# Attention's transfers issued by ScalarE, a halved contraction for the first tiles, one weight split moved ahead of the middle norm

**Profiler page.** The page is one execution under the profiler, slowest core; times in us unless marked ns, Lnnn a source line. Parts: engine busy times, 40 slices in busy tenths (PEclk is TensorE's granted clock), DMA queues, the critical chain, the costliest instruction groups (busy, mean ns, idle before and its releaser), DMA issues.

```text
span 633.4 us, 13692 instructions; the slowest of 8 cores (627.0 to 633.4 us)
## 1 busy us (share of the span) xinstructions
PE 605.3 (96%) x5601; PEld 576.4 (91%) x5601; DVE 466.4 (74%) x798; ACT 370.9 (59%) x623; POOL 115.4 (18%) x181
## 2 busy tenths in 40 slices
PE   2999999999999999999999889999999999999994
PEld 2989999898998989999997668999999999999994
DVE  4887896969698695978587754877778777865432
ACT  4777555566755547484588664765655565554430
POOL 0070010101001010101013100233333333211122
PEclk9999999999999999999999999999999999999997
DMA  8923202121220212018894754746655565557601
GB/s 238 293 63 117 85 16 84 66 85 67 71 80 1 85 68 86 0 65 227 270 303 155 198 150 135 238 143 189 196 173 189 175 187 180 179 179 241 176 30 67
DMA packets 34535, 87.88 MB, mean 139 GB/s; under 512 B 8356, under 2 KB 12836, under 8 KB 33448
## 3 DMA queue, kind: packets, MB, share of 16 engines
q1 hardware_dynamic: 34328, 86.99, 44.5%
q10 hardware_dynamic: 144, 0.01, 0.0%
HBM read 77.45 MB, written 9.54 MB: 137 GB/s over the span
## 4 chain that ended last, share of the span: by engine, by line
PE 90%; DMA 3%; ACT 2%; issue 2%; DVE 1%; POOL 1%; POOLq 0%; SPq 0%; DVEq 0%; ACTq 0%
PE ps L1447 28%; PE ps L1449 27%; PE ps L1448 27%; DMA w_raw<-in_w 3%; PE ps L1654 2%; PE ps L1539 2%; PE ps L1628 2%; PE ps L1562 1%; DVE wv_lo L919 1%; PE ps L1662 1%; PE ps L1458 0%; ACT h_hi L658 0%; PE ps L1673 0%; ACT sq_first L665 0%; ACT xc L616 0%
## 5 line engine op out<-in xcount | busy, mean ns | idle before, releaser
L1447 PE MATMUL ps<-h_hi,w_hi 128*128 128x256 f32 (+1 forms) x512 | 145.6, 284 | 11.9 <-DVE w_lo L1075 11.9
L1447 PE MATMUL ps<-h_hi,s_hi 128*128 128x262 f32 (+1 forms) x512 | 146.6, 286 | 0.8 <-DVE ffr L1290 0.8
L1449 PE MATMUL ps<-h_hi,s_lo 128*128 128x262 f32 (+1 forms) x512 | 145.4, 284 | 0.0
L1448 PE MATMUL ps<-h_lo,s_hi 128*128 128x262 f32 (+1 forms) x512 | 145.3, 284 | 0.0
L1449 PE MATMUL ps<-h_hi,w_lo 128*128 128x256 f32 (+1 forms) x512 | 145.0, 283 | 0.0
L1448 PE MATMUL ps<-h_lo,w_hi 128*128 128x256 f32 (+1 forms) x512 | 144.6, 282 | 0.0
L923 DVE TENSOR_TENSOR s_lo<-w_raw,s_hi 128x1024 fp32r<-128x1024 f32 x88 | 108.0, 1231 | 22.5 <-ACT s_hi L559 22.4
L559 ACT ACTIVATE s_hi<-w_raw 128x1024 fp32r<-128x1024 f32 x88 | 92.1, 1050 | 31.8 <-PE ps L1449 24.0
L1447 PEld LDWEIGHTS ps<-h_hi,w_hi 128*128 128x128 f32 x512 | 97.6, 191 | 11.9 <-DVE w_lo L1075 11.9
L1447 PEld LDWEIGHTS ps<-h_hi,s_hi 128*128 128x128 f32 x512 | 96.8, 189 | 1.9 <-DVE ffr L1290 1.0
L1448 PEld LDWEIGHTS ps<-h_lo,w_hi 128*128 128x128 f32 x512 | 98.0, 191 | 0.0
(11 more groups left out here) (235 smaller groups left out, 1172.1 us busy)
## 6 DMA issues: line engine op xcount, KB each, us to landing
w_raw<-in_w SPq DMA_DIRECT2D x96, 512.0 KB, 4.1
xh<-in_x_past SPq DMA_DIRECT2D x6, 1024.0 KB, 5.3
keys_of_window<-rot SPq DMA_DIRECT2D x7, 512.0 KB, 3.1
values_of_window<-vst SPq DMA_DIRECT2D x14, 256.0 KB, 2.9
kf<-keys_of_window SPq DMA_DIRECT2D x5, 512.0 KB, 9.3
w_raw<-in_w SPq DMA_DIRECT2D x8, 256.0 KB, 4.7
rope<-in_rope_past SPq DMA_DIRECT2D x7, 256.0 KB, 3.6
ks<-in_cache_k SPq DMA_DIRECT2D x4, 448.0 KB, 7.6
```

The lines of the kernel that those rows point to most:

```text
L1447: e.matmul(out, st_hi, mv_hi, start=first, stop=False)
L1448: e.matmul(out, st_hi, mv_lo, start=False, stop=False)
L1449: return e.matmul(out, st_lo, mv_hi, start=False, stop=last)
```

**Timings so far.**

| | before |
|---|---|
| time, median of 3 (lowest to highest) | 635.71 us (634.37 to 636.45) |
| profiled execution, time | 635.15 us |
| its slowest core, span | 633.4 us |
| spans of the eight cores | 627.0 to 633.4 us |
| TensorE busy | 605.3 us (96%) |
| VectorE busy | 466.4 us (74%) |
| ScalarE busy | 370.9 us (59%) |
| GpSimd busy | 115.4 us (18%) |

**Reference program.**

```python
h = rmsnorm(x, g_mix)
xa, ga, q, k, v = split(h @ w_in)                       # 1024 -> 5 x 512
hs = rg_lru(causal_dwconv(xa, conv_a_w, conv_a_b), ...) # gates: block-diagonal 64x64
ya = hs * gelu(ga)
q, k = partial_rope(q), partial_rope(k)
# three (window, dilation) patterns: (128, 1), (512, 4), (2048, 16)
yb = combine_dilations(q, k, v)
x = x + concat[ya, yb] @ w_out                          # 1024 -> 1024
h = rmsnorm(x, g_ffn)                                   # the middle norm
uf = h @ w_ffn_gate                                     # 1024 -> 3072
x = x + (gelu(causal_dwconv3(uf)) * (h @ w_ffn_up)) @ w_ffn_down
y = rmsnorm(x, g_final)
```

**Change tried.** There are three parts.

1. In attention, the three weight tiles AT_OUT+1 to AT_OUT+3, the two masks and the four parts of x_own are issued by ScalarE from inside its loop over steps, after its exponentials, and no longer by SyncE. SyncE's waits on scores, masks, transposes and weighed values ahead of them are gone.
2. At the start, x's first chunk and the first three weight tiles are loaded in halves of the contraction. ScalarE and VectorE split them half by half, the squares are taken within each half, and TensorE runs the first half of three tiles and then their second half, in place of whole tiles in order. The gains move to the head of SyncE's queue. The first mean square comes ahead of tile 4 instead of tile 3.
3. The split of weight tile AT_GU+5 (`ahead(AT_GU + 1)`) comes ahead of the middle norm's square root on ScalarE and its reciprocal on VectorE, instead of inside the first feed-forward step.

```diff
+EARLY, MS0_T = 3, 4
@@ SyncE
-            e.dma_start(xh[:, khalf(0)], a["x_past"][0, :, khalf(0)]).then_inc(x0_loaded[0], 16)
-            e.dma_start(w_raw0[0][:], a["w0"][0]).then_inc(w00_loaded, 16)
-            e.dma_start(xh[:, khalf(1)], a["x_past"][0, :, khalf(1)]).then_inc(x0_loaded[1], 16)
-            for t in range(1, RAW0):
+            e.dma_start(gains[:], a["gains"]).then_inc(gains_loaded, 16)
+            for h in range(2):
+                e.dma_start(xh[:, khalf(h)], a["x_past"][0, :, khalf(h)]).then_inc(x0_loaded[h], 16)
+                for t in range(EARLY):
+                    e.dma_start(w_raw0[t][:, khalf(h)], a["w0"][t, :, khalf(h)]).then_inc(w00_loaded[EARLY * h + t], 16)
+            for t in range(EARLY, RAW0):
                 load_w0(t)
...
             for u in range(3, UNITS):
                 load_values(u)
-                e.wait_ge(scored, u + 1)
-                if u == 5:
-                    e.dma_start(msk_halo[:], a["mask_halo"]).then_inc(msk_loaded[0], 16)
-                elif u == 6:
-                    e.dma_start(msk_smp[:], a["mask_smp"]).then_inc(msk_loaded[1], 16)
-                else:
-                    n = {3: 1, 4: 2, 7: 3}[u]
-                    load_s_half(AT_OUT + n, 0)
-                    e.wait_ge(masked, sets(u - 1) + 1)
-                    load_s_half(AT_OUT + n, 1)
-            e.wait_ge(ya_done, 3)
-            for i in range(2):
-                e.wait_ge(turned, sets(UNITS - 2 + i))
-                e.dma_start(x1[64 * i:64 * i + 32], a["x_own"][64 * i:64 * i + 32]).then_inc(x1_loaded, 16)
-                e.wait_ge(valued, UNITS - 1 + i)
-                e.dma_start(x1[64 * i + 32:64 * i + 64], a["x_own"][64 * i + 32:64 * i + 64]).then_inc(x1_loaded, 16)
@@ ScalarE, start
-            e.dma_start(gains[:], a["gains"]).then_inc(gains_loaded, 16)
...
-            for i in range(4):
-                e.wait_ge(x0_loaded[i // 2], 16)
-                for k in (2 * i, 2 * i + 1):
+            for h in range(2):
+                e.wait_ge(x0_loaded[h], 16)
+                for k in range(KD // 2 * h, KD // 2 * h + KD // 2):
                     e.activation(h_hi[0][:, k, 0:C], xh[:, k], ACT.Copy, scale=gains[:, 0, k:k + 1]).then_inc(hi0_done, 1)
-                if i < 2:
-                    e.wait_ge(w00_loaded, 16)
-                    e.activation(w_hi[0][:, khalf(i), 0:P], w_raw0[0][:, khalf(i)], ACT.Copy).then_inc(w00_hi, 1)
-            split_w0(1)
-            split_w0(2)
-            for i in range(4):
-                e.activation(sq_first[:, 2 * i:2 * i + 2], xh[:, 2 * i:2 * i + 2], ACT.Square).then_inc(sq0_done, 1)
-            for t in range(3, 3 * JT):
+                for t in range(EARLY):
+                    e.wait_ge(w00_loaded[EARLY * h + t], 16)
+                    e.activation(w_hi[0][:, khalf(h), t * P:t * P + P], w_raw0[t][:, khalf(h)], ACT.Copy).then_inc(w00_hi, 1)
+                for i in (2 * h, 2 * h + 1):
+                    e.activation(sq_first[:, 2 * i:2 * i + 2], xh[:, 2 * i:2 * i + 2], ACT.Square).then_inc(sq0_done, 1)
+            for t in range(EARLY, 3 * JT):
@@ ScalarE, attention: after the exponentials of step i + 1
+                if i in (2, 3, 6):
+                    n = AT_OUT + {2: 1, 3: 2, 6: 3}[i]
+                    e.wait_ge(s_lo_done, n - RAW + 1)
+                    for h in range(2):
+                        e.dma_start(w_raw[n % RAW][HD * h:HD * h + HD], a["w"][n, HD * h:HD * h + HD]).then_inc(s_loaded[n % RAW], 16)
+                if i == 4:
+                    e.dma_start(msk_halo[:], a["mask_halo"]).then_inc(msk_loaded[0], 16)
+                if i == 5:
+                    e.dma_start(msk_smp[:], a["mask_smp"]).then_inc(msk_loaded[1], 16)
+                if i in (7, 8):
+                    e.wait_ge(ya_done, 3)
+                    for q in (4 * (i - 7), 4 * (i - 7) + 2):
+                        e.dma_start(x1[16 * q:16 * q + 32], a["x_own"][16 * q:16 * q + 32]).then_inc(x1_loaded, 16)
@@ ScalarE and VectorE, middle norm
             after_out(KD - 1)
+            ahead(AT_GU + 1)
             e.wait_ge(ms2_done, 1)
...
-                    ahead(AT_GU + 2 * f + 1)
+                    if f:
+                        ahead(AT_GU + 2 * f + 1)
@@ TensorE, before chunk 0's remaining tiles
+            for h in range(2):
+                for t in range(EARLY):
+                    e.wait_ge(w00_lo, EARLY * h + t + 1)
+                    s = slice(t * P, t * P + P)
+                    for k in range(KD // 2 * h, KD // 2 * h + KD // 2):
+                        last = product(ps[:, t, 0:C], w_hi[0][:, k, s], w_lo[0][:, k, s], h_hi[0][:, k, 0:C], h_lo[0][:, k, 0:C], k == 0, k == KD - 1)
+                    if h:
+                        last.then_inc(xa_done, 1)
```

More of the change, by code:

```diff
@@ L86 @@
 STREAM = AT_DOWN + N_DOWN
-RAW, RAW0, SPLIT = 4, 7, 5
+RAW, RAW0, SPLIT, EARLY, MS0_T = 4, 7, 5, 3, 4
 START = 1
@@ L239, in build @@
         w0_hi, w0_lo, xa_scaled, tabled = sem("w0_hi"), sem("w0_lo"), sem("xa_scaled"), sem("tabled")
-        w00_loaded, w00_hi, w00_lo = sem("w00_loaded"), sem("w00_hi"), sem("w00_lo")
+        w00_hi, w00_lo = sem("w00_hi"), sem("w00_lo")
+        w00_loaded = [sem(f"w00_loaded{i}") for i in range(2 * EARLY)]
         zeroed, gw_zeroed, gw_hi_done, gw_lo_done, sp_step = (sem(x) for x in ("zeroed", "gw_zeroed", "gw_hi_done", "gw_lo_done", "sp_step"))
@@ L359, in load_w0 @@
             def load_w0(t):
[L360 to L363, removed]
+                if RAW0 <= t < RAW0 + EARLY:
+                    e.wait_ge(w00_lo, EARLY + t - RAW0 + 1)
+                elif t >= RAW0:
+                    e.wait_ge(w0_lo, t - RAW0 - EARLY + 1)
                 e.dma_start(w_raw0[t % RAW0][:], a["w0"][t]).then_inc(w0_loaded[t % RAW0], 16)
@@ L532, in split_h @@
                 if c == 1:
-                    e.wait_ge(w0_lo, 3 * JT - 1)
+                    e.wait_ge(w0_lo, 3 * JT - EARLY)
                 elif c < LAST:
@@ L543, in split_w0 @@
             def split_w0(t):
-                e.wait_ge(w0_loaded[t % RAW0], 16 * (t // RAW0) + (16 if t % RAW0 else 0))
+                e.wait_ge(w0_loaded[t % RAW0], 16 * (t // RAW0) + (16 if t % RAW0 >= EARLY else 0))
                 dst = (*w_hi, wv_hi)[t // JT][:, :, t % JT * P:t % JT * P + P]
@@ L915, in split_w0 @@
             def split_w0(t):
-                e.wait_ge(w0_hi, t)
+                e.wait_ge(w0_hi, t - EARLY + 1)
                 at_ = slice(t % JT * P, t % JT * P + P)
@@ L1067, in _ @@
             e.wait_ge(gains_loaded, 16)
[L1068 to L1077, removed]
+            for h in range(2):
+                for k in range(KD // 2 * h, KD // 2 * h + KD // 2):
+                    e.wait_ge(hi0_done, k + 1)
+                    e.scalar_tensor_tensor(out=h_lo[0][:, k, 0:C], in0=xh[:, k], scalar=gains[:, 0, k:k + 1],
+                                           in1=h_hi[0][:, k, 0:C].bitcast(F32), op0=ALU.mult, op1=ALU.subtract).then_inc(lo0_done, 1)
+                for t in range(EARLY):
+                    at_ = slice(t * P, t * P + P)
+                    e.wait_ge(w00_hi, EARLY * h + t + 1)
+                    e.tensor_tensor(w_lo[0][:, khalf(h), at_], w_raw0[t][:, khalf(h)], w_hi[0][:, khalf(h), at_].bitcast(F32), ALU.subtract).then_inc(w00_lo, 1)
             for i in range(1, 4):
@@ L1464, in in_tiles @@
                 wh, wl = w_hi[first // JT], w_lo[first // JT]
-                for j in range(JT):
+                for j in range(EARLY if c == 0 and first == 0 else 0, JT):
                     t = first + j
                     if c == 0:
-                        if t:
-                            e.wait_ge(w0_lo, t)
-                        if t == 3:
+                        e.wait_ge(w0_lo, t - EARLY + 1)
+                        if t == MS0_T:
                             mean_square(0)
@@ L1484, in in_tiles @@
                     for k in range(KD):
-                        if c == 0 and t == 0:
-                            e.wait_ge(w00_lo, k // 4 + 1)
-                            e.wait_ge(lo0_done, k + 1)
                         s = slice(j * P, j * P + P)
```

**Predicted.** TensorE, busy for 96% of the span, was taken to bound the kernel. From 635.7 us: start -0.2, middle norm -0.7, attention's issues +1, stalls -1, giving 634.8 us, with a range of 632.3 to 637.3 us.

**Effect.** New time over old: 1.0039, so close to no change.

| | before | changed |
|---|---|---|
| time, median of 19 runs each | 635.69 us | 638.42 us |
| ratio to before, with its 95% interval | 1 | 1.0039 (1.0027 to 1.0051) |
| spans of the eight cores in the profiled execution | 627.0 to 633.4 us | 629.0 to 634.7 us |

The change made the kernel slower by 0.39%, about 2.5 us. (Executions in a slower state of the chip, of 650 us and more, are left out of the ratios; three of the experiments ran on chips on which the kernel before, too, took 678 to 681 us, and their times are not compared with the others.)

What follows compares the result with a forecast made beforehand.

Steps and rivals of the forecast that it cites:

- The start: Before the values' matmuls: half tiles gain 0 to 0.5 us, likeliest 0.2, as an earlier first matmul mostly becomes longer waiting.
- the same bytes and the same splits: At the start: these remain ahead of the values' matmuls, so an earlier first matmul mostly becomes a longer wait there.
- the first matmul begins 1 us earlier: At the start: half tiles should let TensorE's first matmul begin about 1 us earlier, after 11.9 us idle before it.
- the wait of 0.8 us there: TensorE reaches the values' matmuls at about 37.2 us and waits until 37.98 for the last weight tiles, split late.
- The middle norm: The split leaves the stretch between reciprocal and first feed-forward product, removing most of the 0.8 us idle; gain 0.7 us.
- Attention: ScalarE takes over twelve issues: about 1 us lost in longer steps, about 1 us gained from shorter stalls.
- 1 us lost to ScalarE's issues: In attention: steps that also have a weight split or copy of ya outlast TensorE's, costing about 1 us together.
- 1 us gained in stalls: In attention: moving transfers may shorten TensorE's 5.0 us of stalls under "issue" by about 1 us, or lengthen them.
- the likeliest way to slower: In attention: late probability copies on ScalarE and remaining stalls cost 3 us, 637.8 us; slower by over 0.3% overall: 0.21.
- the 4.7 us estimated: In attention: ScalarE's twelve issues at 0.39 us each, the time its one issue took at the start.
- these stalls are instruction fetches: In attention: the 5.0 us of mid-series stalls with no program wait look like instruction fetches behind transfers.
- moving attention's transfers would shorten them: In attention: moving transfers may shorten the stalls under "issue" by about 1 us, or lengthen them.

**Why the prediction was wrong.**

I forecast 634.8 us with a range up to 637.3 us and no clear move; measured were 638.4 us, 0.39% over the kernel before. The forecast had a chance of 0.21 for slower by over 0.3%.

**The start was called worth 0 to 0.5 us gained; it costs 3.8 us, and this is the main cause.** With the start alone put back the kernel took 0.9979 of the time before, against 1.0039 with the whole change: 0.60% of 636 us, give or take 1.1 us. The step that failed was the sentence that the same bytes and the same splits stand ahead of the first values matmul, so that nothing there moves. The amounts are the same, the order is not, and the first values matmul begins 1.7 us later on average, attention's first scores 2.5 us later (337.7 against 335.2 us). This is what the runs show behind it:

- The first mean square was moved behind tile 3 of the weights. ScalarE takes its root in order with the weight splits, so it stood still for 3.9 us on average instead of 1.5 us, and VectorE's reciprocal and splits followed late. With the mean square put back alone the scores began 0.9 us earlier than in the changed kernel; the time was 0.9 us less, which is within the uncertainty of two ratios (1.0025 against 1.0039). With it one tile later still the kernel was clearly slower, by 3.8 us. The diff showed the move and the prediction gave it no term.
- The halves of transfers and of work, together, are the rest: with the mean square put back 1.0025 against 0.9979, 2.9 us. The transfers brought less (1.54 MB in the first 10 us against 1.91 MB), and the gates' weights were issued at 11.1 us instead of 8.3. Putting the first transfers back as before, on top of the mean square, gave 1.5 us in time (1.0025 to 1.0001), but the scores began at 336.7 us in both profiled executions, so where it was gained isn't shown. Whether the number of transfers, their place or the length of their rows counts isn't settled; moving the gains alone showed no effect that can be measured.
- With all transfers as before and only the order of the work halved, 1.4 us of the loss were left (1.0001 against 0.9979), and the scores began 1.9 us later than with the start put back. TensorE waited 1.2 us for half tiles right behind its first matmul, and the reload of x, with later weight tiles behind it in the same queue, went out at 19.5 us against 17.1 us. In the changed kernel the reload went out at 17.7 us and that wait was 0.2 us, so this cost belongs to whole transfers with halved work.

So 0.9, 1.5 and 1.4 us are steps of one ladder and not three costs inside the changed kernel. That its start costs the time is shown; how the 2.9 us of the halves divide there stays open.

**That the first matmul begins 1 us earlier** was wrong too: it began at 10.8 us on average, and at 10.4 us before. The half tile is smaller, but by 10 us fewer bytes had come in. That an earlier first matmul would buy little, since the first values matmul waits for weights split late, was the right reading of the wait of 0.8 us there; I used it to bound the gain, and not to see that what delays those splits is paid for.

**The middle norm** was right in kind and small in size. I forecast 0.7 us of gain from the split moved ahead. From the norm's matmul to the end it took 214.9 us before and 213.7 us in the changed kernel, and between 213.7 and 213.9 us in every timed experiment that kept this part. The wait of 0.8 us for the first product is gone.

**Attention** was forecast at 1 us lost to ScalarE's issues and 1 us gained in stalls, and as the likeliest way to slower. With attention's part alone the kernel was at 0.9995 of before (0.9981 to 1.0008). The net of nothing came out, its two terms did not show: the twelve issues took 6.5 us on core 4 of the changed kernel (0.34 to 1.06 us each), more than the 4.7 us estimated, and with attention's part alone attention still took 51.3 us against 52.2 us before, so they fitted into ScalarE's idle time. TensorE's stalls in the middle of matmuls that wait for nothing in the program (the profile's "issue") were 3.8 us before and 3.9 us after on the average of the cores, from 2.5 to 7.7 us on single ones.

The prediction guessed that these stalls are instruction fetches; that wasn't tried, but the traces bear it out. All 61 of them that are over 0.2 us and begin between 340 and 400 us, 27 before and 34 after over the eight cores, ended 1.3 to 1.8 us behind the end of a 16 KB packet of the DMA queue q8, whose kind the profile gives as "instruction". Such packets took 0.9 to 2.4 us each and come 6 us apart on average, so stalls without a tie to them would end anywhere in between. The longest stall on core 4 of the changed kernel, 2.43 us, ended at 378.78 us; here is the queue between 375.5 and 377.5 us (packets, MB, share), whose one packet ended at 377.00 us, and the matmul behind the stall:

```profile
q8 instruction: 1, 0.02, 3.7%
378.78 0.33 PE L1659 MATMUL ps<-vd,pt 128*32 128x64 f32 x4 [2.43 <-issue]
```

That moving attention's transfers would shorten them did not come true in the changed kernel (3.9 us against 3.8 us on average); with attention's part alone they were 2.9 us, in one execution.

The Trainium skill, in DMA: Bandwidth & Descriptors, section Issuing engines are not separate DMA queues, says that transfers started by different engines run on the same 16 DMA engines and that starting them on several engines saves only the time of starting them. By that rule, moving attention's issues saves only SyncE's time; TensorE waited for no transfer inside attention before, and the ratio of 0.9995 agrees.

**What to carry to other kernels.**

When a stage is bound by loads and by splits in queues that work in order, price the order and not the sum of the bytes: follow each engine's list and ask which item the next one stands behind. A small matmul that another engine waits for in order (here a mean square of 0.45 us) belongs as early as its input allows. A reload with the rest of a queue behind it is late by whatever is put ahead of its last reader (2.4 us here, with whole transfers and halved work). Compare the same points on all cores: the slowest core pointed at attention, the averages at the start.

**What the runs showed that I had not expected.**

Moving the mean square behind one more tile delayed the scores by 0.9 us the first time and by 1.9 us the second, and the time by 0.9 and 3.8 us: the first time ScalarE's waits for transfers shrank by 2.1 us and hid most of it, the second time by 1.0 us. TensorE's stalls under "issue" in attention, up to 7.7 us on a core, each end 1.3 to 1.8 us behind a packet of the instruction queue. Cutting three weight tiles by partitions, 64 and 64, brought 1.64 MB in the first 10 us, against 1.91 and 1.93 MB when the same tiles were cut into short rows with as many transfers (one profiled execution for each figure, on other chips than the rest). And the first matmul's time differed between cores of one execution by 3.2 us (8.7 to 11.9 us before), so that a forecast for the first microseconds from one core's trace can be off by more than the whole effect.
